# Norm statistics as one product by a 128x128 matrix of 1/D, with the inverse root on the whole tile

### Which function is being tuned?

```python
def _rms(x):
    xf = x.astype(jnp.float32)
    return xf * lax.rsqrt(jnp.mean(xf * xf, axis=-1, keepdims=True) + EPS)
...
h = (_rms(x) * (1.0 + sc1) + sh1).astype(dt)
z = h @ w_in                                   # a_val, a_gate, u, ga, gb
a = a_val * jax.nn.sigmoid(a_gate)
conv = causal_depthwise_conv(a, conv_w) + conv_b     # 31 taps
mu = jnp.mean(conv, axis=-1, keepdims=True)
var = jnp.mean(jnp.square(conv - mu), axis=-1, keepdims=True)
cn = (conv - mu) * lax.rsqrt(var + EPS) * ln_g + ln_b
o_a = jax.nn.silu(cn) @ w_conv_out
o_b = (pooled(u) @ pool_mix * pool_scale) @ w_pool_out
m = jax.nn.sigmoid(ga) * o_a + jax.nn.sigmoid(gb) * o_b
x = x + g1 * (m @ w_out)
h2 = _rms(x) * (1.0 + sc2) + sh2
x = x + g2 * (jnp.square(jax.nn.relu(h2 @ w_ff1)) @ w_ff2)
y = _rms(x) * final_g
```

### Which lines change?

The sum over the partitions was made by four products with a column of 1/D (one for each 128 tokens, the tokens on the partitions of the result); the small root and reciprocal followed, then a diagonal matrix built by VectorE and a product with a matrix of ones. Now one product with a 128x128 matrix of 1/D gives the mean on all partitions at once, and the inverse root is taken on the whole 128x512 tile, as exp(-0.5 ln(mean + eps)). The layer norm subtracts the mean and multiplies by the inverse root, where it multiplied and added before. Norm3's first step moves from stage U to stage G 0. The norms of the sample tokens stay as they are.

```diff
-        oned = sb("oned", [128, 1]); onedB = Buf("oned")
+        oned = sb("oned", [128, 128]); onedB = Buf("oned")
...
-        def bcast(d, dB, hold=False):
-            ps, pB = get_ps(hold)
-            dg_live.discard(dgbB.index(dB))
-            S.op("pe", lambda e: e.matmul(ps[:, 0:NT], lhsT=ones[:, :], rhs=d[:].rearrange("p q n -> p (q n)"), start=True, stop=True),
-                 reads=[onesB, dB], writes=[pB])
+        def mean_bc(acc, aBuf):
+            ps, pB = get_ps(hold=True)
+            S.op("pe", lambda e: e.matmul(ps[:, 0:NT], lhsT=oned[:, :], rhs=acc[:, :], start=True, stop=True),
+                 reads=[onedB, aBuf], writes=[pB])
             return ps, pB
-        def ssum(ps, pB, c0, acc, aBuf):
...
-        def rms_stats():
...
+        def rstd(ps, pB, out, oB):
+            S.op("act", lambda e: e.activation(out=ps[:, 0:NT], in_=ps[:, 0:NT], func=AF.Ln, bias=epst[:, 0:1], scale=1.0),
+                 reads=[pB, epsB], writes=[pB])
+            S.op("act", lambda e: e.activation(out=out, in_=ps[:, 0:NT], func=AF.Exp, scale=-0.5), reads=[pB], writes=[oB])
+
+        def rms_bc():
+            ps, pB = mean_bc(accN, accNB)
+            rstd(ps, pB, ps[:, 0:NT], pB)
+            return ps, pB
...
-            d, dB = rms_stats()
+            ps, pB = rms_bc()
             yield
-            ps, pB = bcast(d, dB, hold=True)
...
         def ln(t):
-            ps, pB = get_ps()
-            ssum(ps, pB, 0, acc1, acc1B)
-            ssum(ps, pB, 4, acc2, acc2B)
-            st_, stB = ln_small(ps, pB, 128, 4, 4)
-            d1, d1B = make_diag(st_[:, 2, :], stB)
-            d2, d2B = make_diag(st_[:, 3, :], stB)
+            p1, p1B = mean_bc(acc1, acc1B)
+            p2, p2B = mean_bc(acc2, acc2B)
+            q_, qB_ = get_tmp("q")
+            S.op("act", lambda e: e.activation(out=q_[:, 0:NT], in_=p1[:, 0:NT], func=AF.Square), reads=[p1B], writes=[qB_])
+            S.op("dve", lambda e: e.tensor_tensor(out=p2[:, 0:NT], in0=p2[:, 0:NT], in1=q_[:, 0:NT], op=ALU.subtract),
+                 reads=[p2B, qB_], writes=[p2B])
+            rstd(p2, p2B, bcs[:], bcsB)
+            unhold(p2B)
             yield
-            p2, p2B = bcast(d2, d2B)
-            S.op("act", lambda e: e.activation(out=bcs[:], in_=p2[:, 0:NT], func=AF.Copy), reads=[p2B], writes=[bcsB])
-            p1, p1B = bcast(d1, d1B, hold=True)
...
             stage_F(t - 1, t == 1)
             n3 = norm3(t - 1)
-            acts = [(2, step(n3))]
+            acts = []
...
-            stage_G(t, 0, hooks(), chains)
+            stage_G(t, 0, hooks((6, step(n3))), chains)
```

More of the change, by code:

```diff
@@ L238, in build_nc @@
         NDGB = 2
-        dgb = [sb(f"dgb{i}", [128, 4, 128]) for i in range(NDGB)]; dgbB = bufs("dgb", NDGB)
+        dgb = [sb(f"dgb{i}", [128, 1, 128]) for i in range(NDGB)]; dgbB = bufs("dgb", NDGB)
         NDG = 2
@@ L474, in make_diag @@
             return d, dB
-        def bcast(d, dB, hold=False):
-            ps, pB = get_ps(hold)
-            dg_live.discard(dgbB.index(dB))
-            S.op("pe", lambda e: e.matmul(ps[:, 0:NT], lhsT=ones[:, :], rhs=d[:].rearrange("p q n -> p (q n)"), start=True, stop=True),
-                 reads=[onesB, dB], writes=[pB])
-            return ps, pB
-        def ssum(ps, pB, c0, acc, aBuf):
-            for q in range(4):
-                S.op("pe", lambda e, q=q: e.matmul(ps[:, c0 + q:c0 + q + 1], lhsT=acc[:, q * 128:(q + 1) * 128], rhs=oned[:, 0:1],
-                                                   start=True, stop=True), reads=[aBuf, onedB], writes=[pB])
-        def rms_stats():
-            ps, pB = get_ps()
[L490 to L495, removed]
+        def mean_bc(acc, aBuf):
+            ps, pB = get_ps(hold=True)
+            S.op("pe", lambda e: e.matmul(ps[:, 0:NT], lhsT=oned[:, :], rhs=acc[:, :], start=True, stop=True),
+                 reads=[onedB, aBuf], writes=[pB])
+            return ps, pB
+        def rstd(ps, pB, out, oB):
[6 more added lines that the diff above has]
+            return ps, pB
         def mod_half(v, b):
@@ L804, in ln @@
         def ln(t):
-            ps, pB = get_ps()
-            ssum(ps, pB, 0, acc1, acc1B)
-            ssum(ps, pB, 4, acc2, acc2B)
-            st_, stB = ln_small(ps, pB, 128, 4, 4)
-            d1, d1B = make_diag(st_[:, 2, :], stB)
-            d2, d2B = make_diag(st_[:, 3, :], stB)
+            p1, p1B = mean_bc(acc1, acc1B)
[6 more added lines that the diff above has]
+            unhold(p2B)
             yield
-            p2, p2B = bcast(d2, d2B)
-            S.op("act", lambda e: e.activation(out=bcs[:], in_=p2[:, 0:NT], func=AF.Copy), reads=[p2B], writes=[bcsB])
-            p1, p1B = bcast(d1, d1B, hold=True)
             for j in range(NCH):
                 t_, tB_ = get_tmp("n")
-                S.op("dve", lambda e, j=j, t_=t_: e.tensor_tensor(out=t_[:, 0:NT], in0=cf[:, j, :], in1=p1[:, 0:NT], op=ALU.mult),
+                S.op("dve", lambda e, j=j, t_=t_: e.tensor_tensor(out=t_[:, 0:NT], in0=cf[:, j, :], in1=p1[:, 0:NT], op=ALU.subtract),
                      reads=[cfB[j], p1B], writes=[tB_])
-                S.op("pool", lambda e, t_=t_: e.tensor_tensor(out=t_[:, 0:NT], in0=t_[:, 0:NT], in1=bcs[:], op=ALU.add),
+                S.op("pool", lambda e, t_=t_: e.tensor_tensor(out=t_[:, 0:NT], in0=t_[:, 0:NT], in1=bcs[:], op=ALU.mult),
                      reads=[tB_, bcsB], writes=[tB_])
@@ L1164, in n1_start @@
                 sq_add(sn, xch(0, j), xTB[0][j])
-            d, dB = rms_stats()
-            ps, pB = bcast(d, dB)
+            ps, pB = rms_bc()
             for j in range(NCH):
@@ L1169, in n1_start @@
                      reads=[xTB[0][j], pB], writes=[cfB[j]])
+            unhold(pB)
         def n1_apply():
```

### What does the profiler show before the change?

The page is one execution under the profiler, slowest core; times in us unless marked ns, Lnnn a source line. Parts: engine busy times, 40 slices in busy tenths (PEclk is TensorE's granted clock), DMA queues, the critical chain, the costliest instruction groups (busy, mean ns, idle before and its releaser), DMA issues.

```text
span 1273.0 us, 25253 instructions; the slowest of 8 cores (1258.3 to 1273.0 us)
## 1 busy us (share of the span) xinstructions
PE 1122.4 (88%) x6514; PEld 539.5 (42%) x6514; DVE 665.7 (52%) x1065; ACT 516.3 (41%) x952; POOL 471.6 (37%) x417
## 2 busy tenths in 40 slices
PE   1599696875999999988999999999999999979995
PEld 0354343423445455543444444434444444424442
DVE  1311122222568777763579887655797887440002
ACT  3136364332445631343436603545365035236500
POOL 4135643326322324565612234765122156520011
PEclk9999798588999999998999999999999999979998
DMA  9999477345977999768488778674477644523421
GB/s 176 194 178 163 68 129 141 82 133 147 218 139 130 177 189 173 191 188 250 133 168 176 187 160 226 194 251 164 120 215 189 174 167 145 190 99 108 158 100 66
DMA packets 40686, 205.51 MB, mean 161 GB/s; under 512 B 4016, under 2 KB 4400, under 8 KB 26544
## 3 DMA queue, kind: packets, MB, share of 16 engines
q0 software_dynamic: 20160, 76.62, 37.6%
q1 hardware_dynamic: 20384, 127.28, 29.5%
HBM read 237.58 MB, written 45.34 MB: 222 GB/s over the span
## 4 chain that ended last, share of the span: by engine, by line
PE 79%; DMA 7%; DVE 5%; issue 4%; POOL 3%; ACT 2%; POOLq 0%; DVEq 0%; ACTq 0%; SPq 0%
PE ps L388 51%; PE ps L1122 17%; PE ps L721 7%; DMA ring<-wblk 5%; PE ps L485 2%; DMA xT<-xin 1%; DVE tn L654 1%; POOL dgp L709 1%; PE ps L479 1%; DVE xT L680 1%; POOL accN L452 1%; DMA yo<-xT 1%; POOL tp L896 1%; PE ps L726 1%; POOL tn L819 1%
## 5 line engine op out<-in xcount | busy, mean ns | idle before, releaser
L781 DVE SCALAR_TENSOR_TENSOR ps<-aext,cw_sb,ps 128x512 f32<-128x512 bf16 x552 | 368.8, 751 | 4.9 <-PE ps L721 4.9
L388 PE MATMUL ps<-h,ring 128*128 128x512 bf16 x1280 | 297.3, 388 | 22.5 <-DVE stat L800 6.3
L388 PE MATMUL ps<-s_t,ring 128*128 128x512 bf16 x1280 | 294.1, 386 | 22.7 <-DMA ring<-wblk 12.6
L1122 PE MATMUL ps<-r2f,ring 128*128 128x512 bf16 x1024 | 223.3, 379 | 0.0
L452 POOL TENSOR_TENSOR accN<-accN,tq 128x512 f32<-128x512 f32 x84 | 106.7, 1270 | 279.2 <-ACT tq L462 274.1
L388 PEld LDWEIGHTS ps<-h,ring 128*128 128x128 bf16 x1280 | 124.3, 100 | 177.6 <-issue 44.9
L388 PEld LDWEIGHTS ps<-s_t,ring 128*128 128x128 bf16 x1280 | 124.2, 99 | 174.0 <-issue 37.1
L335 POOL DMA_DIRECT2D ring<-wblk x72 | 52.9, 736 | 266.5 <-PE ps L388 190.9
L1122 PEld LDWEIGHTS ps<-r2f,ring 128*128 128x128 bf16 x1024 | 99.7, 98 | 118.9
L462 ACT ACTIVATE tq<-xT 128x512 f32<-128x512 f32 x84 | 51.0, 626 | 213.3 <-DVE xT L1126 184.8
L721 PE MATMUL ps<-aext,dgp 128*128 128x512 bf16 x440 | 112.3, 389 | 17.6 <-POOL dgp L709 17.6
(11 more groups left out here) (132 smaller groups left out, 977.0 us busy)
## 6 DMA issues: line engine op xcount, KB each, us to landing
ring<-wblk POOLq DMA_DIRECT2D x72, 1024.0 KB, 12.6
ring<-wscr SPq DMA_DIRECT2D x68, 1024.0 KB, 6.0
wscr<-ring SPq DMA_DIRECT2D x32, 1024.0 KB, 10.2
xT<-xin SPq DMA_DIRECT2D x8, 1024.0 KB, 8.1
yo<-xT SPq DMA_DIRECT2D x12, 512.0 KB, 4.3
yo<-xT SPq DMA_DIRECT2D x8, 256.0 KB, 2.2
ncs_old<-sconv SPq DMA_DIRECT2D x1, 1664.0 KB, 15.7
xT<-shist POOLq DMA_DIRECT2D x4, 272.0 KB, 30.4
```

The source lines that it names most:

```text
L388: S.op("pe", lambda e, l=l, r=r, i=i: e.matmul(ps[:, c0:c1], lhsT=l, rhs=r, start=(i == 0), stop=(i == n - 1)), reads=lB + rB, writes=[pB])
L781: S.op("dve", lambda e, j=j, k=k, ps=ps: e.scalar_tensor_tensor(out=ps[:, 0:NT], in0=aext[:, j, k:k + NT], scalar=cw[:, j, k:k + 1], in1=p ...
L1122: S.op("pe", lambda e, k=k, pw=pw, slot=slot: e.matmul(pw[:, 0:NT], lhsT=slot[:, k * 128:(k + 1) * 128], rhs=r2f[:, k * 512:(k + 1) * 512] ...
```

### How fast was the old version?

| | |
|---|---|
| median of 3 runs | 1276.41 us (1270.38 to 1278.04) |
| profiled execution | 1274.54 us, span 1273.0 us |
| PE busy | 1122.4 us (88%) |
| DVE busy | 665.7 us (52%) |
| ACT busy | 516.3 us (41%) |
| POOL busy | 471.6 us (37%) |
| PE's share of the chain that ended last | 79% |
| narrow products L485, share of the chain | 2% |
| broadcast products L479, share of the chain | 1% |
| ACT table loads at L492 and L797 | 11 and 5, 1283 ns each |

### Did it help?

The edit hardly moved the run time (-0.39%).

| | before | after |
|---|---|---|
| median of 11 runs | 1273.36 us | 1266.86 us |
| ratio of after to before, 95% interval | | 0.9961 [0.9944, 0.9978] |
| span of the profiled execution, slowest core | 1273.0 us | 1265.4 us |
| PE busy | 1122.4 us | 1105.9 us |
| DVE busy | 665.7 us | 650.3 us |

The kernel became 0.4% faster, about 5 us by the ratio (3 to 7 by its interval). Of the 11 runs one before and two after took 5 to 13% longer with cores at a lower clock, and the ratio leaves these slow runs out. TensorE has 16.5 us less to do, ScalarE 19 us more.

A forecast was written before the change was run, and what follows sets the result against it. The prediction took TensorE to set the time where the change acts. Removed products -17 us, last norms -1 and added waits +8 summed to -10 us, giving 1266 us, 8 times in 10 between 1256 and 1278.

The forecast's parts named there:

- within 1%: Whole kernel: time within 1% of before, chance 0.51; faster by over 1% 0.35, slower by over 1% 0.14.
- The forecast gain: Whole kernel: -17 - 1 + 8 = -10 us.
- Eleven RMS norms and four layer norms give 17 us: TensorE's queue: narrow products removed, 0.92 us per RMS norm and 1.68 per layer norm, save 10.1 + 6.7 = 17 us.
- 2 us of waiting on each tile, 8 us in all: Tiles: TensorE's bank waits, norm3's added table load and later sigmoids cost 2 us a tile, 8 us in all.
- 2 to 4: Second gate stage: 2 to 4 us of TensorE waiting for a bank, against 0.66 + 1.74 us before.
- One more table load a tile for norm3: Norm3's new place between tanhs: one more table load, counted within the 2 us on each tile.
- About 1 us more for the last norms: Last norm2 and last norm: uncovered chain shortens, at norm2 from 6.8 to some 5 us; about 1 us more gained.
- The strongest other case: ScalarE: separate tables for logarithm and exponential, every switch stalling TensorE; sixteen more loads, 20 us instead of 8, giving 1280 us.

### Why was the prediction right in the time and wrong in where it came from?

The time, 1266 us in a range of 1256 to 1278, was right, and within 1% was the likeliest case. But it started from a median of three runs, 1276.4 us; over eleven runs the kernel before takes 1273.4. The forecast gain was 10 us, the measured one about 5 (ratio 0.9961, interval 0.9944 to 0.9978). That the time came out near is luck in good part: a gain in the transfers that the prediction did not have made up for a cost in the steady stages that it put too low. Stage times below are means of the eight cores.

**The main cause of the measured gain: one load of x comes earlier, because the writes of y are no longer queued behind a weight block.** x is a tile's input and y its result, and tile 2's x goes into the buffer that tile 0's y leaves. In the kernel before, that load was issued 53 to 57 us after the end of tile 0's MLP, and stage CO of tile 1 (the convolution branch's output projection) took 22.5 us (26.6 on the slowest core); after the change it is issued at 45 to 50 us and CO takes 17.0. Before, ScalarE stood 7 to 8 us for x on three of the eight cores, and these three were the slowest of all; after, on none. With that load alone held back to 55 us, the changed kernel took 1276.1 us, 0.5% slower than before the change (about 2 us of that are the hold's own excess). And the kernel before, with nothing changed but that one weight block waits until VectorE has written the last of tile 0's result, took 0.9965 of its time (interval 0.9949 to 0.9982): as much as the whole change. There CO took 19.3 us, so the block's place is 3.1 of CO's 5.5 us; most of the rest is a lower clock that followed a wait of 1.8 us there and not in the changed kernel, for a reason that no run shows. The prediction looked at no transfer at all, because the chain put 79% on TensorE; it had 1% for the load of x and 1% for y's writes in the same list.

**"Eleven RMS norms and four layer norms give 17 us": right as work, wrong as time.** The prediction took every product removed from TensorE as time. TensorE's busy time fell by 16.5 us. But in the steady tiles its stages did not shrink: stage A (the gated projection) of tiles 1 to 3 became 6.4 us longer in sum, the two gate stages 4.5 us, only U (the pooling input) lost 2.7. TensorE arrives earlier at waits that VectorE and ScalarE end. Adding 15.6 us of useless products ahead of those waits showed it: the kernel took 1264.2 us, no longer than without them, and five of the six padded stages were shorter.

**"2 us of waiting on each tile, 8 us in all": the wait was there, the cost three times as large.** In A, U and the gate stages of tiles 1 to 3 some 10 us of products went (0.92 for norm2, 0.8 for norm3, 1.7 for the layer norm, three times), yet they are 8.2 us longer: 18 us came back, 6 on a tile. TensorE stands 9.6 us longer there, 3.2 on a tile, and its busy time fell by only 1.3 us: the other 9 us are products at the lower clock. Of the two, the wait was put too small and the clock left out. The exponential that frees the bank waits for more than its own chain: in the last tile the subtraction ahead of it stood 1.4 us behind norm3 on VectorE, and the wait was 3.8 to 5.2 us, not 2 to 4. And the longer single waits are followed by a lower clock: behind them, on the slowest core, 8 to 11 products ran at 0.43 us each (granted clock 0.5, 1.2 GHz) instead of 0.216, 1.6 to 2.3 us a time. Of the wait in the second gate stage a third is banks: with the means in idle banks it fell from 4.7, 5.2 and 3.8 to 3.2, 3.8 and 2.2 us; the rest stands behind ScalarE's row of table load, logarithm, exponential and the reload for the tanh. One more table load a tile for norm3, which the prediction had in its 2 us, did not come: the root of the tiles' norms needed 15 loads before and the logarithm 15 after, the tanh 8 and 9.

**"About 1 us more for the last norms": the right place, too small.** With nothing to cover them, the last norm2 gave 2.6 us and the last norm3 2.3, 4.8 in all, against some 2.8 by the prediction (two norms' narrow products and 1 us). At the very end neither kernel needs a table load, so the last norm3 had only the shorter chain.

**The strongest other case, separate tables for logarithm and exponential and 1280 us, did not occur.** The trace has 15 table loads at the logarithm's line and none at the exponential's. The Trainium skill has the same ("ScalarE: Activation LUTs", section "Table sets: the hidden batching unit": one set holds both), and the trace agrees.

**Which half did it.** With the layer norm put back and only the RMS norms changed the kernel took 0.9984 of the time before (interval 0.9966 to 1.0002, which overlaps that of the whole change), so the times do not divide the gain. By the stages, the layer norm's half brings y's writes 3 us earlier and 2.9 of CO's 5.5 us, and pays with the long wait; the RMS half brings the short end (4.8 us) and pays in stage A, and how it shortens CO is not shown. Stage A of tile 1 lost as much as those of tiles 2 and 3, though a wait of 2.1 us stood there before: TensorE now stands 1.8 us longer in it, and the lower clock follows on all eight cores, where it was on three.

The sum, by means of the cores: -4.9 at the last two norms, -7.3 in CO and O, +8.2 in A, U and the gates, +0.2 in tile 0, -3.8 us; the time is that of the slowest core, and the slowest cores differ more in CO (26.6 and 16.7 us).

### What carries over to other kernels?

When TensorE is the busiest engine, work taken from it is time only where the next wait is not set by another engine: ask of each stage what ends its last wait, and expect TensorE to arrive there earlier and wait longer, here with a lower clock behind the wait. Before crediting a change with its arithmetic, look at what it does to the order of transfers; here one weight block ahead of or behind three writes was worth as much as the whole rewrite. A bank or buffer held across a chain of three engines is priced by the chain with all that stands ahead of it in each engine's queue, not by its own instructions.

### What did the runs show of the hardware that was not expected?

- A wait of TensorE can cost more than its length. In the kernel after, the waits of 2.26 to 5.24 us in stage A and the second gate stage of tiles 1 to 3 were followed by a granted clock of 0.5 in 44 of 48 cases (six places on eight cores); in the kernel before, where the longest wait of each of these stages is 1.4 to 2.6 us, in 8 of 48. A window behind such a wait in stage A of tile 3 had 10 products in 3.40 us at a clock of 0.51, against 16 in 3.33 us at 1.00 with useless products ahead of the wait. That useless products can shorten a stage follows from it. The length alone does not decide: behind the same wait of 1.8 us in CO of tile 2 the clock fell on four of eight cores before and on none after, and behind the 2.36 us in A of tile 3 on all eight after, on two with the layer norm put back.
- In the kernel before three writes of 512 KB landed 7.7 to 10.0 us after their issue, a weight block of 1 MB having been issued by another queue ahead of them; the first of the three landed 0.2 to 1.0 us behind that block on every core. With the block behind them, in the kernel after and in the two runs that held it back, it was 2.6 to 6.1 us. The Trainium skill ("DMA: Bandwidth & Descriptors", section "Queues, rings and completion order") says that each DMA engine takes turns between the queues that have work for it, packet by packet; longer landing times under a shared load fit that, but no run here shows the turns themselves.
- Logarithm and exponential on a 128x512 tile took 662 and 582 ns, against 595 ns for a tanh; the load of their table, 1283 ns, is as much as both, and in the row that the tanh waits for, its own table's 1283 ns come on top.
